# Routing order: tile 3 routed alone ahead of all, and chosen in the turn of the first dense tile

## The chip, the cores and the metric

One Trainium2 chip, one core of it. The metric is device time in microseconds (us) for one execution of the whole kernel; the median of several runs is compared. The engines are TensorE (PE, its weight loads PEld), VectorE (DVE), ScalarE (ACT), GpSimd (POOL) and SyncE (SP, which here only issues DMAs).

## What is computed

One step of a decoder layer: mixing by mLSTM and stick-breaking attention for 1024 prompt rows and 64 sample rows, and then a PEER expert layer. Only the expert layer of the prompt rows matters here:

```python
qry = (xf @ w_query).reshape(T, 8, 2, 128)
sa = einsum('thd,nd->thn', qry[:, :, 0], sub_keys_a)      # 128 keys per half
sb = einsum('thd,nd->thn', qry[:, :, 1], sub_keys_b)
va, ia = top_k(sa, 16); vb, ib = top_k(sb, 16)
cand = va[..., :, None] + vb[..., None, :]                # product keys
top_s, pos = top_k(cand, 16)                              # 16 of 16384 experts per head
gates = softmax(top_s)                                    # 8 heads x 16 = 128 picks a row
out = sum over picks of gate * gelu(expert_u[e] . x) * expert_v[e]
```

## The kernel before

The kernel runs in phases, and a phase begins when all engines have ended the one before. The last two phases are `routing` and `apply`. The 1024 prompt rows are 8 tiles of 128. Tiles 4 to 7 (`D0` to `D1`, "dense") are computed in `apply` by going through all 16384 experts, and need a table of gates `G_d`. Tiles 0 to 3 (`GATHER_TILES`, "gathered") fetch their 128 picks a row; `JOB_TILES = [3, 0, 1, 2]` is the order in which `apply` does so. For tile 3 the picks (`ids`, `pick_gates`) must be there when `apply` begins; for tiles 0 to 2 `routing` only stores the scores (`sc_d`), and `apply` makes the choice itself.

`routing` does three kinds of work:

- **Routing a tile**: DVE sums the squares (`norm_sum`, L2520), ACT takes the root (`norm`, L2443 and L2445), DVE scales and shifts (`norm_scale`, L2526 and L2528), PE transposes (`turn`), ACT and DVE copy the two halves out (`keep_turned`, L2451 and L2536), and PE makes the queries in four groups (`queries`, L2388) and the scores (`score`, L2399), each copied out by ACT. SP loads a 2 MB quarter of `w_query` for each group.
- **Choosing a tile** (`choose`), nearly all on DVE: `STEPS` = 30 pieces (16 of a top-16 over 128 scores, one that forms the candidates, 8 of a top-16 over 50 candidates, 4 that look up the experts' numbers for two heads each, and one for the gates). ACT takes one exponential (L2486).
- **Spreading a dense tile**: in 16 slots, DVE makes one-hot tiles (`hot`, L2548, two instructions), ACT weighs one of them (`gate_a`, L2472, 8 instructions), PE multiplies them (`spread`, L2416), ACT takes the result out (`keep` of the slot before, L2480), and SP stores 2 MB for every fourth slot (L2320).

The three are laid side by side by hand in turns j = -1 to 4 of 16 slots each (`SLOTS`). In each slot every engine's program has its part in a fixed order: on DVE the norm sum, one piece of the choice, the one-hot pair, the norm scale, then more pieces (two in slots 0 to 3, one later), then the copy after the transposes. `CHOSEN` = 13: the choice ends by slot 12, and PE turns the picks of a dense tile in slot 13. `turns[j]` lists the tiles that are routed in turn j; a second tile in a turn begins some slots later. Before, in order:

| turn | routed | chosen | spread |
|---|---|---|---|
| -1 | 4 | - | - |
| 0 | 5, 0 | 4 | - |
| 1 | 6, 1 | 5 | 4 |
| 2 | 7, 2 | 6 | 5 |
| 3 | 3 | 7 | 6 |
| 4 | - | 3 | 7 |

After turn 4 DVE copies the choice of tile 3 into `ids` and `pick_gates` (L2588, L2589). `LAST` is tile 3. Scores of gathered tiles share one buffer, `scores_g`, so a tile's scores overwrite those of the gathered tile before it.

Of the kernel before, what the change touches and what calls it, by code (L numbers as in the profile page):

```python
# [30 lines left out]
NT = SEQ // P  # L31
# [19 lines left out]
D0, D1 = 4, 8  # L51
TD = (D1 - D0) * P
GATHER_TILES = [0, 1, 2, 3]
JOB_TILES = [3, 0, 1, 2]
# [2175 lines left out]
def routing(nc, io, sem, mod_d, x1_d, XT, G_d, hf_d, sc_d, ids, pick_gates, **_):  # L2230
# [5 lines left out]
    ND = D1 - D0  # L2236
    ROUND = 1.5 * 2.0 ** 23
    is_dense = lambda k: D0 <= k < D1


    rest = [k for k in range(NT) if not is_dense(k)]
    turns = {-1: [D0]}
    for j in range(ND):
        n = len(rest)
        turns[j] = [D0 + j + 1] * (j + 1 < ND) + rest[j * n // ND:(j + 1) * n // ND]
    turns[ND] = []
    asked = [k for j in range(-1, ND + 1) for k in turns[j]]
    SLOTS = 16


    STEPS, CHOSEN = 2 * PH + 1 + PH + PH // 2 + 1, 13
# [2 lines left out]

    groups = lambda j: (2, 3, 4, 5) if len(turns[j]) > 2 else (2, 4, 5, 7)
    GS = GATHER_TILES
    LAST = asked[-1]
    assert sorted(asked) == list(range(NT)) and rest == GS and LAST == JOB_TILES[0]
    nth_kept = {k: n for n, k in enumerate([k for k in asked if not is_dense(k)])}
    with ExitStack() as ctx:  # L2260
        sb = lambda n, s, d=F32: ctx.enter_context(nc.sbuf_tensor(n, s, d))
# [9 lines left out]
        c = Choice(sb, "r")  # L2271
# [12 lines left out]
        soft_v, soft_a, made, made_t, kT_set = sem("soft_v"), sem("soft_a"), sem("made"), sem("made_t"), sem("kT_set")  # L2284
        hf_kept, sg_kept = sem("hf_kept"), sem("sg_kept")
# [6 lines left out]
        scores = lambda k: sc[:, (k - D0) % 2] if is_dense(k) else sg  # L2292
# [8 lines left out]
        @block.sync  # L2301
        def _(sp):
            load_rows(sp, gain[:, :], mod_d, 4 * D, False).then_inc(mods_in, 16)
            load_rows(sp, shift[:, :], mod_d, 3 * D, False).then_inc(mods_in, 16)

            def load(i):
                k = asked[i]
                if i >= 2:
                    sp.wait_ge(x_free, i - 1)
                sp.dma_start(xp[:, i % 2, :], x1_d[k * P:(k + 1) * P, :]).then_inc(x_in[i % 2], 16)  # L2310

            def load_query(n):
                if n >= 2:
                    sp.wait_ge(q_out, n - 1)
                sp.dma_start(w_q[:, n % 2, :, :], io["w_query"][0, :, n % NG * 512:(n % NG + 1) * 512].rearrange("(k p) n -> p k n", p=P)).then_inc(wq_in[n % 2], 16)

            def keep(d, quarter):
                q = d * (P // HT) + quarter
                sp.wait_ge(g_kept, d * (P // GT) + (quarter + 1) * HT // GT)
                sp.dma_start(G_d[q], gs[:, q % NS_, :, :]).then_inc(g_stored[q % NS_], 16)  # L2320

            load(0)
            for n, name in enumerate(("sub_keys_a", "sub_keys_b")):
                sp.dma_start(sub_rows[:, n, :], io[name][0]).then_inc(sub_in, 16)
            load_query(0)
            load_query(1)
            load(1)
            for j in range(-1, ND + 1):
                for s in range(SLOTS):
                    for i, k, at in in_turn(j, s):  # L2330
                        if at == 0 and i + 2 < len(asked):
                            load(i + 2)
                        if at == 1 and not is_dense(k):
                            sp.wait_ge(h_d, i + 1)
                            sp.dma_start(hf_d[hf_at(k):hf_at(k) + P, :], hf[:, :]).then_inc(hf_kept, 16)
                        if at in groups(j) and NG * i + groups(j).index(at) + 2 < NG * len(asked):
                            load_query(NG * i + groups(j).index(at) + 2)
                        if at == groups(j)[-1] + 1 and not is_dense(k) and k != LAST:
                            sp.wait_ge(sc_copied, NG * (i + 1))
                            sp.dma_start(sc_d[GS.index(k)], sg[:, :, :]).then_inc(sg_kept, 16)  # L2340
                    if j >= 1 and s % 4 == 3 and s > 3:
                        keep(j - 1, s // 4 - 1)
                if j >= 1:
                    keep(j - 1, P // HT - 1)
            sp.wait_ge(hf_kept, 16 * len(GS))
            sp.wait_ge(sg_kept, 16 * (len(GS) - 1))
            for i in range(NS_):
                sp.wait_ge(g_stored[i], 16 * len(range(i, ND * P // HT, NS_)))
# [13 lines left out]
        def _(pe):  # L2362
# [54 lines left out]
                m.then_inc(g_out, 1)  # L2417

            done = 0
            for j in range(-1, ND + 1):  # L2420
                for s in range(SLOTS):
                    if s == CHOSEN and 0 <= j < ND:
                        turn_picks(j, done)
                    for i, k, at in in_turn(j, s):
                        if at == 1:
                            if j >= 1:
                                pe.wait_ge(kT_set, j)
                            turn(i)
                            done = i + 1
                        if at in groups(j):  # L2430
                            queries(i, k, groups(j).index(at))
                        if at - 1 in groups(j):
                            score(i, k, groups(j).index(at - 1))
                    if j >= 1:
                        spread((j - 1) * SLOTS + s)

        @block.scalar
        def _(act):
# [21 lines left out]
            def copy_scores(i, k, g):  # L2460
                n = NG * i + g
                act.wait_ge(sc_out, n + 1)
                if g == 0 and is_dense(k) and k - D0 >= 2:
                    act.wait_ge(made, k - D0 - 1)
                if g == 0 and not is_dense(k) and nth_kept[k] >= 1:
                    act.wait_ge(sg_kept, 16 * nth_kept[k])
                act.activation(scores(k)[:, 4 * g:4 * g + 4, :], psS[:, :].rearrange("p (j t) -> p j t", t=P), ACT.Copy).then_inc(sc_copied, 1)

            def gate_a(i, d, n):
# [9 lines left out]
                    act.wait_ge(g_stored[q % NS_], 16 * (q // NS_))  # L2479
                act.activation(gs[:, q % NS_, :, t0:t0 + GT], psG[:, i % 2, :, :].rearrange("p t a -> p a t"), ACT.Copy).then_inc(g_kept, 1)  # L2480

            for j in range(-1, ND + 1):
                for s in range(SLOTS):
                    if 0 <= j <= ND and s == CHOSEN - 2:
                        act.wait_ge(soft_v, j + 1)
                        act.activation(c.gates[:, :, :], c.gates[:, :, :], ACT.Exp).then_inc(soft_a, 1)  # L2486
                    for i, k, at in in_turn(j, s):
                        if at == 0:
                            norm(i)
                    if j >= 1:  # L2490
                        gate_a((j - 1) * SLOTS + s, j - 1, s)
                        if s >= 1:
                            keep((j - 1) * SLOTS + s - 1)
                    for i, k, at in in_turn(j, s):
                        if at == 1:
                            keep_turned(i, k)
                        if at in groups(j):
                            copy_queries(i, groups(j).index(at))
                        if at - 1 in groups(j):
                            copy_scores(i, k, groups(j).index(at - 1))  # L2500
                if j >= 1:
                    keep(j * SLOTS - 1)

        @block.vector
        def _(dve):
# [52 lines left out]
                dve.drain()  # L2558
                dve.sem_inc(made, 1)

            for j in range(-1, ND + 1):
                if 0 <= j <= ND:
                    k = D0 + j if j < ND else LAST
                    first = NG * asked.index(k)
                    scores_in = lambda u: dve.wait_ge(sc_copied, first + u // 4 + 1)
                    pieces = choose(dve, c, scores(k), scores_in, soft_v, soft_a, j)
                else:
                    pieces = iter(())
                for s in range(SLOTS):
                    if s == 0 and j >= 1:  # L2570
                        keep_picks(j - 1)
                    for i, k, at in in_turn(j, s):
                        if at == 0:
                            norm_sum(i, k)
                    next(pieces, None)
                    if j >= 1:
                        hot((j - 1) * SLOTS + s, j - 1, s)
                    for i, k, at in in_turn(j, s):
                        if at == 0:
                            norm_scale(i)  # L2580
                    for _ in range(2 if s < STEPS - 2 * CHOSEN else 1):
                        next(pieces, None)
                    for i, k, at in in_turn(j, s):
                        if at == 1:
                            keep_turned(i, k)
                    if s == CHOSEN - 1 and 0 <= j < ND:
                        split()
            dve.tensor_copy(ids[:, 0, :], c.found_i[:, :])  # L2588
            dve.tensor_copy(pick_gates[:, 0, :], c.gates[:, :, :].rearrange("p h k -> p (h k)"))  # L2589


def apply(nc, io, sem, pool_dma_sem, mod_d, x1_d, XT, G_d, hf_d, sc_d, ids, pick_gates, **_):
# [397 lines left out]
```

## Time and profile before

| what | us |
|---|---|
| median of 3 runs | 4078.99 (4075.14 to 4079.21) |
| the profiled execution, its time | 4071.82 |
| the profiled execution, its span | 4069.9 |
| `routing` in it, from the first to the last of its work | 1523 to 2130 |
| PE busy | 3485.9 (86%) |
| DVE busy | 2780.3 (68%) |
| ACT busy | 906.5 (22%) |

Times in the trace count from the start of the span. The share of a whole span is a mean over stages with different limits; what a change in `routing` is worth must be read within those 607 us. In the trace's rows the time in square brackets is the engine's idle time before the instruction, and behind the arrow stands what ended it.

### The profile page before, as it was taken

The numbers are of one execution on the slowest core, as the hardware profiler recorded it, in microseconds if no ns is written. First come the engines' busy times: TensorE is split into PE (matmuls) and PEld (weight loads), VectorE is DVE, ScalarE is ACT, GpSimd is POOL, SyncE is SP. The second block draws the span as 40 slices with busy tenths as digits, with TensorE's granted clock in tenths as the row PEclk, the third lists the DMA queues.
The fourth block names the chain that finished last, engine by engine and source line by source line (L and its number), as shares of the span: only waits on it lengthen the run. The fifth ranks groups of instructions, "written<-read, shape, count | busy, mean of one in ns | idle before, by whom it ended". The sixth has DMA issues, their size and how long they took to land. (4 is left out here: it accounts for less than half of the span.)

```text
span 4069.9 us, 40026 instructions
## 1 busy us (share of the span) xinstructions
PE 3485.9 (86%) x13263; PEld 1955.8 (48%) x13263; DVE 2780.3 (68%) x5242; ACT 906.5 (22%) x1899; POOL 1579.0 (39%) x1396
## 2 busy tenths in 40 slices
PE   7356599995888877888649999999999999999996
PEld 2143255442545547888634444444444444444442
DVE  1133244777456644888975888888897898877777
ACT  0002121100456641355541111101111111111110
POOL 0344200265000000000005766667665676566664
PEclk9667799997699988999869999999999999999998
DMA  7554343498311116566329999999999999999997
GB/s 253 180 153 166 101 157 109 162 385 308 125 44 47 37 25 212 192 244 238 124 100 364 373 378 376 354 375 406 387 369 368 374 392 385 348 401 388 385 372 262
DMA packets 358909, 1060.51 MB, mean 261 GB/s; under 512 B 33408, under 2 KB 92080, under 8 KB 354864
## 3 DMA queue, kind: packets, MB, share of 16 engines
q0 software_dynamic: 183872, 664.90, 43.5%
q1 hardware_dynamic: 174832, 393.05, 26.6%
q8 instruction: 107, 1.75, 0.2%
q14 instruction: 98, 0.80, 0.1%
HBM read 992.26 MB, written 65.31 MB: 260 GB/s over the span
## 5 line engine op out<-in xcount | busy, mean ns | idle before, releaser
L2772 PE MATMUL psH<-XT,e_uT 128*128 128x512 f32 x2048 | 931.0, 596 | 8.9 <-ACT e_uT L2809 6.2
L2785 PE MATMUL psY<-e_v,e_W 128*128 128x512 f32 x2048 | 881.5, 592 | 0.0
L2718 POOL DMA_INDIRECT pick_u<-in_expert_u,ids x512 | 670.6, 1310 | 386.4 <-DVE pick_dot L2886 278.2
L2902 DVE SCALAR_TENSOR_TENSOR acc<-pick_v,pick_w,acc 128x1024 f32<-128x1024 f32 x508 | 652.4, 1284 | 170.0 <-DMA pick_v<-in_expert_v,ids 128.1
L2726 POOL DMA_INDIRECT pick_v<-in_expert_v,ids x512 | 575.5, 1124 | 236.6 <-issue 143.6
L2886 DVE CUSTOM_DVE_ANT_0 e_junk<-pick_u,x_rows 128x1024 bf16<-128x1024 f32 x512 | 624.5, 1220 | 22.3 <-DMA pick_u<-in_expert_u,ids 10.8
L2785 PEld LDWEIGHTS psY<-e_v,e_W 128*128 128x128 f32 x2048 | 389.1, 190 | 489.8 <-issue 489.8
L2772 PEld LDWEIGHTS psH<-XT,e_uT 128*128 128x128 f32 x2048 | 371.1, 191 | 380.8 <-issue 372.6
L756 PE MATMUL ps_p<-w_in_sb,hT 128*128 128x512 f32 x896 | 393.9, 599 | 0.0
L2809 ACT ACTIVATE e_uT<-psU 128x512 f32<-128x512 f32 x256 | 152.3, 596 | 719.5 <-PE psU L2764 678.8
L756 PEld LDWEIGHTS ps_p<-w_in_sb,hT 128*128 128x128 f32 x896 | 170.3, 192 | 206.8 <-issue 206.6
L2416 PE MATMUL psG<-hot_a,hot_b 128*128 128x128 f32 x1024 | 160.3, 322 | 122.6 <-ACT hot_a L2472 122.5
L2695 POOL DMA_DIRECT2D e_scores<-sc_d x3 | 1.8, 601 | 607.0 <-POOLq L103 607.0
L2416 PEld LDWEIGHTS psG<-hot_a,hot_b 128*128 128x128 f32 x1024 | 148.5, 231 | 133.2 <-ACT hot_a L2472 133.2
L2764 PEld LDWEIGHTS psU<-e_ident,e_u 128*128 128x128 f32 x1024 | 129.3, 142 | 156.2 <-issue 134.3
L2352 POOL IOTA number_i<- 128x128 int32 x1 | 0.2, 234 | 513.8 <-POOLq L103 513.8
L726 POOL DMA_INDIRECT room<-in_expert_u,s_ids x64 | 79.6, 1244 | 301.4 <-DVEq L1056 276.3
L2472 ACT ACTIVATE hot_a<-hot_a,kT 128x128 f32<-128x128 f32 x512 | 156.3, 388 | 166.8 <-DVE hot_a L2548 166.6
L2813 ACT ACTIVATE pick_dot<-pick_dot 128x8 f32<-128x8 f32 x64 | 13.2, 206 | 788.0 <-DVE pick_dot L2886 788.0
L2764 PE MATMUL psU<-e_ident,e_u 128*128 128x128 f32 x1024 | 155.4, 275 | 20.2 <-POOLq L2703 19.4
L1564 DVE TENSOR_SCALAR zb<-psZ,sb_bias_sb 128x128 f32<-128x128 f32 (+7 forms) x64 | 52.3, 817 | 147.3 <-PE psZ L1352 145.5
L2388 PE MATMUL r_psQ<-XT,w_query_sb 128*128 128x128 f32 x1024 | 123.3, 284 | 10.9 <-DVE XT L2536 9.4
(573 smaller groups left out, 4231.9 us busy)
## 6 DMA issues: line engine op xcount, KB each, us to landing
w_query_sb<-in_w_query SPq DMA_DIRECT2D x32, 2048.0 KB, 8.1
e_u<-in_expert_u SPq DMA_DIRECT2D x128, 512.0 KB
e_v<-in_expert_v SPq DMA_DIRECT2D x128, 512.0 KB
G_d<-G_stage SPq DMA_DIRECT2D x16, 2048.0 KB, 10.7
e_g<-G_d SPq DMA_DIRECT2D x16, 2048.0 KB
w_ada<-in_w_ada POOLq DMA_DIRECT2D x16, 1024.0 KB, 10.2
h_w_in<-in_w_in SPq DMA_DIRECT2D x7, 2048.0 KB, 9.2
w_in_sb<-in_w_in SPq DMA_DIRECT2D x7, 2048.0 KB, 10.3
```

What stands on the lines that cost most here:

```text
L756: m = pe.matmul(ps_p[s % 4][:, :], hT[:, k, j, :], w[:, n % 2, j, :], start=j == 0, stop=j == KD - 1)
L2388: m = pe.matmul(psQ[:, u * P:(u + 1) * P], w_q[:, n % 2, j, u * P:(u + 1) * P], turned(k, j), start=j == 0, stop=j == KD - 1)
L2416: m = pe.matmul(psG[:, i % 2, t, :], ob[:, i % NO, t, :], oa[:, i % NO, t, :], start=True, stop=True)
L2472: m = act.activation(oa[:, i % NO, t, :], oa[:, i % NO, t, :], ACT.Copy, scale=kT[:, d % 2, 2, n * GT + t:n * GT + t + 1])
L2718: pool.indirect_dma_start(gu[:, i % NGU, :], None, io["expert_u"][0], bass.IndirectOffsetOnAxis(ids[:, q % 2, j:j + 1], 0)).then_inc(pu_in ...
L2726: pool.indirect_dma_start(gv[:, i % NGV, :], None, io["expert_v"][0], bass.IndirectOffsetOnAxis(ids[:, q % 2, j:j + 1], 0)).then_inc(pv_in ...
L2764: t = pe.transpose(psU[:, half, j * P:(j + 1) * P], u[:, a % NU, c * P:(c + 1) * P], ident[:, :])
L2772: m = pe.matmul(psH[a % 2][:, :], uT[:, a % 2, j, :], XT[:, j, :], start=j == 0, stop=j == KD - 1)
L2785: m = pe.matmul(psY[i % NY][:, :], W[:, (b * NBK + t) % NW, k * P:(k + 1) * P], v[:, t, half_cols(half)], start=t == 0, stop=t == NBK - 1)
L2809: act.activation(uT[:, a % 2, 4 * half:4 * half + 4, :], psU[:, half, :].rearrange("p (j e) -> p j e", e=P), ACT.Copy).then_inc(u_kept, 1)
L2886: dve.tensor_tensor_reduce(junk[:, :], gu[:, i % NGU, :], xg[:, :], 1.0, 0.0, ALU.mult, ALU.add, dot[:, i // PB % 2, i % PB:i % PB + 1]).t ...
L2902: dve.scalar_tensor_tensor(out=sums_q, in0=gv[:, i % NGV, :], scalar=wgt[:, m % 2, o:o + 1], in1=sums_q, op0=ALU.mult, op1=ALU.add).then_i ...
```

## The change

Tile 3 is taken out of the list that is laid over the turns and gets a turn of its own, -2, ahead of all. Its choice moves from turn 4 to turn -1, beside the routing of tile 4. The copies into `ids` and `pick_gates` stand at slot 12 of turn -1. Tiles 0, 1 and 2 are now the second tiles of turns 1, 2 and 3:

| turn | routed | chosen | spread |
|---|---|---|---|
| -2 | 3 | - | - |
| -1 | 4 | 3 | - |
| 0 | 5 | 4 | - |
| 1 | 6, 0 | 5 | 4 |
| 2 | 7, 1 | 6 | 5 |
| 3 | 2 | 7 | 6 |
| 4 | - | - | 7 |

```diff
-    rest = [k for k in range(NT) if not is_dense(k)]
-    turns = {-1: [D0]}
+    LAST = JOB_TILES[0]
+    rest = [k for k in range(NT) if not is_dense(k) and k != LAST]
+    turns = {-2: [LAST], -1: [D0]}
     for j in range(ND):
         n = len(rest)
         turns[j] = [D0 + j + 1] * (j + 1 < ND) + rest[j * n // ND:(j + 1) * n // ND]
     turns[ND] = []
-    asked = [k for j in range(-1, ND + 1) for k in turns[j]]
+    asked = [k for j in range(-2, ND + 1) for k in turns[j]]
...
                 if g == 0 and not is_dense(k) and nth_kept[k] >= 1:
-                    act.wait_ge(sg_kept, 16 * nth_kept[k])
+                    if nth_kept[k] == 1:
+                        act.wait_ge(soft_v, 1)
+                    else:
+                        act.wait_ge(sg_kept, 16 * (nth_kept[k] - 1))
...
-                    if 0 <= j <= ND and s == CHOSEN - 2:
-                        act.wait_ge(soft_v, j + 1)
+                    if -1 <= j < ND and s == CHOSEN - 2:
+                        act.wait_ge(soft_v, j + 2)
                         act.activation(c.gates[:, :, :], c.gates[:, :, :], ACT.Exp).then_inc(soft_a, 1)
...
-            for j in range(-1, ND + 1):
-                if 0 <= j <= ND:
-                    k = D0 + j if j < ND else LAST
+            for j in range(-2, ND + 1):
+                if -1 <= j < ND:
+                    k = D0 + j if j >= 0 else LAST
                     first = NG * asked.index(k)
                     scores_in = lambda u: dve.wait_ge(sc_copied, first + u // 4 + 1)
-                    pieces = choose(dve, c, scores(k), scores_in, soft_v, soft_a, j)
+                    pieces = choose(dve, c, scores(k), scores_in, soft_v, soft_a, j + 1)
...
                     if s == CHOSEN - 1 and 0 <= j < ND:
                         split()
-            dve.tensor_copy(ids[:, 0, :], c.found_i[:, :])
-            dve.tensor_copy(pick_gates[:, 0, :], c.gates[:, :, :].rearrange("p h k -> p (h k)"))
+                    if s == CHOSEN - 1 and j == -1:
+                        dve.tensor_copy(ids[:, 0, :], c.found_i[:, :])
+                        dve.tensor_copy(pick_gates[:, 0, :], c.gates[:, :, :].rearrange("p h k -> p (h k)"))
+                        dve.drain()
```

The loops of SP, PE and ACT over the turns begin at -2 too. Three lines are added above the engines' programs, so `hot` is L2551 and the norm sum L2523 in the changed kernel.

Two places where the order changes. The first is DVE at the end of a choice. Before, the first choice is that of tile 4: behind it stand the split of the expert numbers (`ab`), the turned picks (`kT`), the norm sum of the next tile and a piece of the next choice:

```order
L2219 CAST r_found_i<-r_found 128x128
L2221 TENSOR_REDUCE r_gsum<-r_gates 128x8
L2223 RECIPROCAL r_gsum<-r_gsum 128x8
L2225 TENSOR_TENSOR r_gates<-r_gates,r_gsum 128x128
L2553 TENSOR_SCALAR ab<-r_found 128x128
L2555 TENSOR_SCALAR ab<-ab 128x128
L2557 SCALAR_TENSOR_TENSOR ab<-ab,r_found 128x128
L2540 COPY kT<-r_psT 128x384
L2520 ISA hf,r_ssq<-r_x 128x1024
```

In the changed kernel the first choice is that of tile 3, and behind it stand the two copies, the norm sum of tile 5 and the first piece of tile 4's choice, and only then tile 5's norm scale:

```order
L2225 TENSOR_TENSOR r_gates<-r_gates,r_gsum 128x128
L2592 COPY ids<-r_found_i 128x128
L2593 COPY pick_gates<-r_gates 128x128
L2523 ISA hf,r_ssq<-r_x 128x1024
L2523 ISA r_ssq 128x1
L2170 MAX r_va<-scores 128x8
L2172 MAX_INDEX r_ia<-r_va,scores 128x8
L2173 MATCH_REPLACE r_spare<-r_va,scores 128x128
L2175 MAX r_va<-r_spare 128x8
L2177 MAX_INDEX r_ia<-r_va,r_spare 128x8
L2529 SCALAR_TENSOR_TENSOR hf<-r_x,r_rstd,r_gain 128x1024
```

So a whole choice of 30 pieces now stands on DVE between the norm scale of tile 4 and that of tile 5. The second place is DVE at the end of the phase. Before, the one-hot pairs of turn 4 are set apart by pieces of tile 3's choice:

```order
L2548 TENSOR_TENSOR hot_a<-number,kT 128x1024
L2548 TENSOR_TENSOR hot_b<-number,kT 128x1024
L2210 TENSOR_SCALAR r_posf<-r_pos 128x16
L2212 TENSOR_TENSOR r_away<-r_cand_e,r_posf 128x800
L2215 TENSOR_REDUCE r_found<-r_away 128x16
L2210 TENSOR_SCALAR r_posf<-r_pos 128x16
L2212 TENSOR_TENSOR r_away<-r_cand_e,r_posf 128x800
L2215 TENSOR_REDUCE r_found<-r_away 128x16
```

In the changed kernel the 16 pairs of turn 4 follow each other, and the phase ends behind the last:

```order
L2551 TENSOR_TENSOR hot_a<-number,kT 128x1024
L2551 TENSOR_TENSOR hot_b<-number,kT 128x1024
L2551 TENSOR_TENSOR hot_a<-number,kT 128x1024
L2551 TENSOR_TENSOR hot_b<-number,kT 128x1024
L2260 UNCONDITIONAL_BRANCH
```

## Rows read from the trace of the kernel before

**Rows 1.** The page's chain that ended last, by engine.
```profile
PE 43%; DMA 2%; DVE 1%; POOL 1%; issue 0%; DVEq 0%; SPq 0%; ACT 0%; ACTq 0%
```

**Rows 2.** Busy time by stretch (stretch, length, PE, PEld, DVE, ACT, POOL, clock, DMA, GB/s).
```profile
1523.00:1579.00 56.00, 38.34 (x298) 36.70 (x298) 7.97 (x19) 7.15 (x14) 0.60 (x4) 0.81 0.71 245
1579.00:1669.00 90.00, 71.71 (x595) 69.30 (x595) 68.34 (x258) 11.46 (x24) 0.00 (x0) 0.92 0.59 204
...
2017.60:2121.40 103.80, 49.87 (x256) 46.42 (x256) 87.39 (x259) 53.80 (x146) 0.00 (x0) 0.69 0.19 81
```

**Rows 3.** DVE in order of time, end of turn -1 (start, duration, line, operation).
```profile
1551.38 0.29 DVE L2170 MAX8 r_va<-scores 128x8 f32<-128x128 f32 x1 [7.83 <-ACT scores L2467]
...
1578.92 1.28 DVE L2526 SCALAR_TENSOR_TENSOR hf<-r_x,r_rstd,r_gain 128x1024 f32<-128x1024 f32 x1 [25.75 <-ACT r_rstd L2445]
```

**Rows 4.** PE in order of time, tile 5 in turn 0.
```profile
1592.03 8.90 PE L2388 MATMUL r_psQ<-XT,w_query_sb 128*128 128x128 f32 x64 [8.51 <-DVE XT L2536]
...
1628.73 1.16 PE L2399 MATMUL r_psS<-sub_keys_T,qT 128*128 128x128 f32 x8 [0.69 <-ACT qT L2458]
```

**Rows 5.** DVE in order of time, tile 0 within turn 0.
```profile
1615.56 1.23 DVE L2520 CUSTOM_DVE_ANT_0 hf<-r_x 128x1024 f32<-128x1024 f32 x1 [0.18 <-issue]
...
1616.88 0.21 DVE L2170 MAX8 r_ts<-r_cand 128x8 f32<-128x50 f32 x1
...
1621.99 1.28 DVE L2526 SCALAR_TENSOR_TENSOR hf<-r_x,r_rstd,r_gain 128x1024 f32<-128x1024 f32 x1 [3.73 <-ACT r_rstd L2445]
...
1624.71 0.21 DVE L2170 MAX8 r_ts<-r_cand 128x8 f32<-128x50 f32 x1
...
1630.80 0.69 DVE L2536 COPY hT_g<-r_psT 128x512 f32<-128x512 f32 x1 [1.80 <-PE r_psT L2375]
1631.41 0.20 DVE L2170 MAX8 r_ts<-r_cand 128x8 f32<-128x50 f32 x1
```

**Rows 6.** DVE in order of time, from the end of turn 0's choice.
```profile
1656.41 0.23 DVE L2553 TENSOR_SCALAR ab<-r_found 128x128 f32<-128x128 f32 x1
...
1658.76 1.23 DVE L2520 CUSTOM_DVE_ANT_0 hf<-r_x 128x1024 f32<-128x1024 f32 x1 [0.23 <-issue]
...
1661.95 1.23 DVE L2548 TENSOR_TENSOR hot_a<-number,kT 128x1024 f32<-128x1024 f32 x1
1663.09 1.22 DVE L2548 TENSOR_TENSOR hot_b<-number,kT 128x1024 f32<-128x1024 f32 x1
1669.17 1.28 DVE L2526 SCALAR_TENSOR_TENSOR hf<-r_x,r_rstd,r_gain 128x1024 f32<-128x1024 f32 x1 [4.86 <-ACT r_rstd L2445]
```

**Rows 7.** ACT in order of time, end of turn 3 and turn 4.
```profile
2008.88 2.43 ACT L2472 ACTIVATE hot_a<-hot_a,kT 128x128 f32<-128x128 f32 x8
...
2012.12 2.44 ACT L2472 ACTIVATE hot_a<-hot_a,kT 128x128 f32<-128x128 f32 x8
...
2016.70 1.02 ACT L2480 ACTIVATE G_stage<-psG 128x1024 f32<-128x1024 f32 x1 [1.23 <-PE psG L2416]
2017.62 2.43 ACT L2472 ACTIVATE hot_a<-hot_a,kT 128x128 f32<-128x128 f32 x8
...
2120.40 1.02 ACT L2480 ACTIVATE G_stage<-psG 128x1024 f32<-128x1024 f32 x1 [1.24 <-PE psG L2416]
```

**Rows 8.** PE in order of time, spreads at the turn from 3 to 4.
```profile
2014.61 2.05 PE L2416 MATMUL psG<-hot_a,hot_b 128*128 128x128 f32 x16 [1.19 <-ACT hot_a L2472]
...
2025.30 3.67 PE L2416 MATMUL psG<-hot_a,hot_b 128*128 128x128 f32 x16 [3.15 <-ACT hot_a L2472]
```

**Rows 9.** DVE's last copies, and SP's first DMA of the next phase.
```profile
2114.32 0.22 DVE L2588 COPY ids<-r_found_i 128x128 int32<-128x128 int32 x1
...
2130.36 0.32 SPq L183 DMA_DIRECT2D e_gate<-mod_d  x1
```

**Rows 10.** DMA issues between 1900 and 2131 us (count, size, median us to landing).
```profile
G_d<-G_stage SPq DMA_DIRECT2D x10, 2048.0 KB, 6.5
...
hf_d<-hf SPq DMA_DIRECT2D x1, 512.0 KB, 12.4
```

More of the change, by code:

```diff
@@ L2256, in routing @@
     GS = GATHER_TILES
-    LAST = asked[-1]
-    assert sorted(asked) == list(range(NT)) and rest == GS and LAST == JOB_TILES[0]
+    assert sorted(asked) == list(range(NT)) and sorted(rest + [LAST]) == GS
     nth_kept = {k: n for n, k in enumerate([k for k in asked if not is_dense(k)])}
@@ L2419, in _ @@
             done = 0
-            for j in range(-1, ND + 1):
+            for j in range(-2, ND + 1):
                 for s in range(SLOTS):
@@ L2480, in keep @@
                 act.activation(gs[:, q % NS_, :, t0:t0 + GT], psG[:, i % 2, :, :].rearrange("p t a -> p a t"), ACT.Copy).then_inc(g_kept, 1)
-            for j in range(-1, ND + 1):
+            for j in range(-2, ND + 1):
                 for s in range(SLOTS):
-                    if 0 <= j <= ND and s == CHOSEN - 2:
-                        act.wait_ge(soft_v, j + 1)
+                    if -1 <= j < ND and s == CHOSEN - 2:
+                        act.wait_ge(soft_v, j + 2)
                         act.activation(c.gates[:, :, :], c.gates[:, :, :], ACT.Exp).then_inc(soft_a, 1)
@@ L2559, in split @@
                 dve.sem_inc(made, 1)
-            for j in range(-1, ND + 1):
-                if 0 <= j <= ND:
-                    k = D0 + j if j < ND else LAST
+            for j in range(-2, ND + 1):
+                if -1 <= j < ND:
+                    k = D0 + j if j >= 0 else LAST
                     first = NG * asked.index(k)
                     scores_in = lambda u: dve.wait_ge(sc_copied, first + u // 4 + 1)
-                    pieces = choose(dve, c, scores(k), scores_in, soft_v, soft_a, j)
+                    pieces = choose(dve, c, scores(k), scores_in, soft_v, soft_a, j + 1)
                 else:
```

## The prediction

> **What bounds the kernel now.** I read the page's chain first. It is the chain of the phase `apply`, nearly all PE [rows 1], and says nothing of `routing`, because a phase starts only when every engine has left the one before. What `routing` costs is its length, so I cut it at its turns with the busy times by stretch [rows 2] and then read each engine in order of time at the edges of the turns.
>
> The reader is to see three different limits. In turn -1, the first 56 us, DVE works for 8 us; PE makes the queries of tile 4. In turn 0, 90 us, DVE (68.3) and PE (71.7) are about as busy as each other, and neither is full. In turn 4, 103.8 us, DVE is busy for 87.4 (and the gaps between its short instructions take most of the rest), ACT for 53.8, PE for 49.9 at a granted clock of 0.69 [rows 2]. So turn 4 is DVE's: it chooses tile 3 and makes the one-hot pairs in between, and ACT and PE wait for it. What ends the phase is the last evacuation on ACT at 2120.40 + 1.02 = 2121.42 [rows 7] and the store behind it; the next phase's first DMA is issued at 2130.36 [rows 9], 8.9 us later.
>
> The question is then what a choice costs where it goes, against what it costs where it is.
>
> **What the change takes away: the choice in turn 4.** Without it DVE only makes 16 pairs. A pair takes 1661.95 to 1664.31, 2.36 us [rows 6]. ACT needs more than that: weighing 8 columns and one evacuation repeat every 2012.12 - 2008.88 = 3.24 us where nothing makes ACT wait [rows 7]. So turn 4 becomes ACT's. Its first slot has no evacuation; an evacuation takes 2017.62 - 2016.70 = 0.92, so the slot is 3.24 - 0.92 = 2.32. Then 14 slots of 3.24 are 45.36. The last slot with both evacuations is what turn 3's shows, 2012.12 to 2017.72, 5.60. Together 53.3 us against 2121.42 - 2017.62 = 103.8: **50.5 us are saved**. The store behind it stays 8.9 us: each quarter of `G_d` would now be issued every 4 x 3.24 = 13.0 us, lands after 6.5 in the median [rows 10], and has three buffers.
>
> **What it adds: a turn on DVE.** Turn -2 is the old turn -1 with tile 3 for tile 4: 56 us with the same instructions, and turn 1, 2 and 3 have the same shape as before (a gathered tile beside a dense one in 1 and 2, one gathered tile in 3). Only turn 0 has changed and turn -1 is new. I measure from norm scale to norm scale on DVE, since all else in a turn hangs on that. Before, turn 0 goes from 1578.92 [rows 3] to 1669.17 [rows 6], **90.25 us**.
>
> In the changed kernel turns -1 and 0 have one routed tile and one choice each. The price of that is read off the old turn 0: from the norm scale to the end of the choice, 1578.92 to 1656.41, 77.49 us [rows 3, 6], less what tile 0 put between on DVE. That is [rows 5] the norm sum, 1616.88 - 1615.38 = 1.50; the norm scale with its wait, 1624.71 - 1618.26 = 6.45; the copy with its wait, 1631.41 - 1629.00 = 2.41. Together 10.36, so **67.13 us** for each of the two turns. DVE doesn't wait within them: the scores that it chooses from were ready before.
>
> - Turn -1 ends with the two copies, 0.22 each [rows 9], and a drain: 0.45. Then the norm sum of tile 5 and one piece, 1658.76 to 1661.95 with 0.23 ahead of it [rows 6]: 3.42. ACT has had nothing to do for long, so the root is ready. Turn -1: 67.13 + 0.45 + 3.42 = 71.0.
> - Turn 0 ends as it did: split, turned picks, norm sum, piece, one-hot pair, 1656.41 to 1664.31, 7.90 [rows 6]. Before, DVE then waited 4.86 us for ACT, which was still copying tile 0's scores; that wait is gone. Turn 0: 67.13 + 7.90 = 75.0.
>
> The sum is 146.0 against 90.25: **55.8 us are added** ahead of turn 1. Everything from turn 1's norm scale on hangs on DVE's copy and one-hot pairs, so it moves by that as a whole.
>
> **PE is no cover.** Tile 4's routing on PE ends within 1629.89 - 1578.92 = 51.0 us of its norm scale [rows 3, 4], and tile 5's hf comes only 71 us after it, because DVE's program has the whole choice in between. PE idles some 20 us in each of the two turns. The moved choice is therefore paid almost whole: 55.8 of 67.1. In turn 4 it was paid at 50.5, because there ACT's 53.3 us lay under the same stretch. The old turn 0 hid tile 0's routing on PE under tile 4's choice; the new one has nothing there, and the new turn -1 wins nothing from the DVE wait of 25.75 us [rows 3], since only one piece stands ahead of it.
>
> **What costs nothing.** The store of tile 3's hf (`hf_d`) now stands in turn -2, and tile 4's norm sum waits for it. Such a store lands in 12.4 us [rows 10]; the norm sum has the 25.75 us of idle time before the norm scale as its cover. What it takes from the `w_query` loads is bounded by a quarter of a 2 MB transfer, 6.5 / 4 = 1.6 us, at most, and nothing at least; I take 0. ACT's new wait for `soft_v` ahead of tile 0's scores is met a turn earlier. SP's `sc_d` store of tile 2 in turn 3 stands between two `G_d` stores; it waits only for scores that ACT has then copied.
>
> **Sum.** 55.8 - 50.5 = **+5.3 us**. The profiled execution took 4071.82 (span 4069.9), so its like would take 4077.1. The median of the runs is 7.2 above the profiled one: 4078.99 + 5.3 = **4084.3**. That is 0.13% more, below the 0.2% (8 us) that a measurement of this kernel can tell from no change.
>
> **The unknown: TensorE's clock in turn 4.** No stretch of before has 16 spreads at ACT's pace. With 1.19 us of idle time before it a spread took 2.05 us, the higher level; with 3.15 us before it, 3.67, the lower level of 1.2 GHz [rows 8]. At ACT's pace the idle time is 3.24 - 2.05 = 1.19, the first row's, so I take 2.05. If the lower level held all turn, PE would set the pace: 15 x (3.67 - 3.24) = 6.5 us more.
>
> The Trainium skill speaks against me here (TensorE: Matmul & The Clock Gate, section "HAM oscillation — how this bites in real kernels"): short bursts of small products with waits in between fall back to half the clock again and again. By it the sum would be +11.8 instead of +5.3; the two rows agree with it for the longer wait alone.
>
> **Rivals.**
> - *PE stays at 1.2 GHz in turn 4*: +11.8, 4090.8. For it: 0.69 over the old turn 4 [rows 2]. Against: the waits there were DVE's, and at 3.67 a slot PE would have no idle time left. 0.17.
> - *A dependency of the front that I priced at nothing comes in* (the `w_query` loads at 1.6, PE's slower clock after 20 us of idle time at the start of turns 0 and 1 reaching ACT and so the next norm): decides from 3 us on, +8.3 and more, 4087.3 to 4091. Against: tile 5's scores are needed on DVE 20 us after PE has made them. 0.10.
> - *The shift is partly absorbed*: if waits like the 4.86 us one [rows 6] at the starts of turns 2 and 3 were also ones of work that isn't shifted, 9.7 us would come back: -4.4, 4074.6. Against: PE and ACT there work on tiles that DVE handed them in that same turn. 0.07.
> - *Faster: the choice is hidden under tile 4's queries*, as the change's words have it. That needs the next tile's norm scale ahead of the rest of the choice, so that both turns last PE's 51 us: 102 - 90.25 = +11.8 in front, and -38.7 in all, 4040.3. It decides as soon as turn -1 is shorter than 60 us or so. Against: the order of DVE's program. 0.04.
> - *Forecast*: 0.62.
>
> **How the numbers follow.** The forecast's own range is the sum with 0 to 3 us for the unknown at each side, 4081 to 4088, and the medians themselves scatter by 4 us. For 8 in 10 it goes down to 4078 (towards the absorbed shift) and up to 4093 (the low clock with a microsecond or two). Within 0.2%: the forecast's most and the absorbed shift, 0.66. Slower by over 0.2%: the two slower rivals, 0.27. Faster: the hidden choice and a little of the absorbed shift, 0.07.
>
> **What would show it.** Right: turn 4's weighings 3.24 us apart with ACT never waiting for DVE, from first weighing to last evacuation 53 us; norm scales of tiles 4, 5 and 6 71 and 75 us apart, DVE without a wait between; turn 1's norm scale without a wait, 56 us later than before. Wrong: a turn -1 near 51 us, spreads of 3.6 us in turn 4, or turns 1 to 3 of another length than before.

## The result and the profile after

| | before | after |
|---|---|---|
| median of 32 runs | 4072.61 (4064.43 to 4085.30) | 4079.05 (4070.10 to 4088.77) |
| ratio to before | | 1.0015 (1.0009 to 1.0021) |
| profiled execution, span | 4069.9 | 4076.6 |
| `routing`, SP's first DMA of it to its first of `apply` | 607.56 | 615.92 |

The changed kernel is slower by 0.15%, 6 us; 5.3 were forecast. Single runs scatter by up to 13 us around the median, so the parts are best read from `routing` alone. It grew by 8.36 us, 3 more than forecast. That the time came closer to the forecast than the phase did is luck: it rests on some 2 us outside `routing` that nobody forecast. The forecast of 4084.3 for the time itself is 5 us too high, because the median of 3 runs that it started from (4078.99) was 6.4 above that of 32.

The busy time by stretch of the changed kernel, cut at its turns: -2, -1, 0, 4 and the last store (the columns are those of [rows 2]):

```profile
1528.30:1584.30 56.00, 38.28 (x298) 36.65 (x298) 7.89 (x18) 7.35 (x14) 0.79 (x4) 0.81 0.71 253
1584.30:1655.20 70.90, 36.84 (x296) 35.58 (x296) 60.77 (x249) 5.98 (x12) 0.00 (x0) 0.78 0.43 151
1655.20:1730.90 75.70, 38.20 (x299) 36.54 (x299) 64.11 (x254) 7.20 (x17) 0.00 (x0) 0.75 0.34 119
...
2080.30:2135.30 55.00, 35.36 (x256) 32.50 (x256) 32.13 (x28) 52.21 (x145) 0.00 (x0) 0.94 0.36 153
2135.30:2144.30 9.00, 0.00 (x0) 0.00 (x0) 0.00 (x0) 0.07 (x1) 0.00 (x0) 0.56 0.55 233
```

The old turn 0 of 90 us [rows 2] has become two stretches of 70.9 and 75.7 us, in each of which DVE is busy for over 60 us and PE for 37 to 38. Turn 4 has fallen from 103.8 us with DVE at 87.4 [rows 2] to 55.0 with ACT at 52.2.

DVE in order of time, from the norm scale of tile 4 to that of tile 6; it answers to [rows 3, 6]:

```profile
1584.32 1.28 DVE L2529 SCALAR_TENSOR_TENSOR hf<-r_x,r_rstd,r_gain 128x1024 f32<-128x1024 f32 x1 [25.75 <-ACT r_rstd L2445]
...
1651.41 0.23 DVE L2592 COPY ids<-r_found_i 128x128 int32<-128x128 int32 x1
1651.55 0.22 DVE L2593 COPY pick_gates<-r_gates 128x128 f32<-128x128 f32 x1
1651.98 1.22 DVE L2523 CUSTOM_DVE_ANT_0 hf<-r_x 128x1024 f32<-128x1024 f32 x1 [0.21 <-issue]
...
1655.23 1.28 DVE L2529 SCALAR_TENSOR_TENSOR hf<-r_x,r_rstd,r_gain 128x1024 f32<-128x1024 f32 x1
...
1724.44 0.56 DVE L2543 COPY kT<-r_psT 128x384 f32<-128x384 f32 x1 [1.02 <-PE r_psT L2408]
...
1730.87 1.29 DVE L2529 SCALAR_TENSOR_TENSOR hf<-r_x,r_rstd,r_gain 128x1024 f32<-128x1024 f32 x1
```

No wait for a root stands at 1655.23 or 1730.87; the 4.86 us of [rows 6] are gone. PE is the one that waits, here for tile 5:

```profile
1657.88 1.97 PE L2375 MATMUL r_psT<-r_ident,hf 128*128 128x128 f32 x8 [22.59 <-DVE hf L2531]
```

ACT at the edge of turns 3 and 4 and at the end, which answers to [rows 7]:

```profile
2079.38 1.02 ACT L2483 ACTIVATE G_stage<-psG 128x1024 f32<-128x1024 f32 x1 [1.24 <-PE psG L2416]
2080.30 4.77 ACT L2475 ACTIVATE hot_a<-hot_a,kT 128x128 f32<-128x128 f32 x16
2086.60 1.02 ACT L2483 ACTIVATE G_stage<-psG 128x1024 f32<-128x1024 f32 x1 [1.53 <-PE psG L2416]
2087.52 2.43 ACT L2475 ACTIVATE hot_a<-hot_a,kT 128x128 f32<-128x128 f32 x8
...
2090.76 2.44 ACT L2475 ACTIVATE hot_a<-hot_a,kT 128x128 f32<-128x128 f32 x8
...
2134.25 1.02 ACT L2483 ACTIVATE G_stage<-psG 128x1024 f32<-128x1024 f32 x1 [1.24 <-PE psG L2416]
```

The pitch is 2090.76 - 2087.52 = 3.24 us, and ACT never waits for DVE. Within the turn it waits once for PE, 1.53 us. PE's rows at that place say why (they answer to [rows 8]):

```profile
2077.30 2.05 PE L2416 MATMUL psG<-hot_a,hot_b 128*128 128x128 f32 x16 [1.19 <-ACT hot_a L2475]
2082.79 6.63 PE L2416 MATMUL psG<-hot_a,hot_b 128*128 128x128 f32 x32 [3.44 <-ACT hot_a L2475]
2090.01 2.05 PE L2416 MATMUL psG<-hot_a,hot_b 128*128 128x128 f32 x16 [0.59 <-ACT hot_a L2475]
2093.25 2.05 PE L2416 MATMUL psG<-hot_a,hot_b 128*128 128x128 f32 x16 [1.19 <-ACT hot_a L2475]
```

After 3.44 us without work two spreads take 6.63 us together; all others of the turn take 2.05. The granted clock (the column before the last two) was 0.50 over the slow two and 1.00 over the rest of the turn, the lower and the higher of its two levels:

```profile
2081.85:2088.68 6.83, 5.89 (x27) 5.89 (x28) 2.07 (x2) 5.29 (x17) 0.00 (x0) 0.50 0.64 269
2088.70:2134.20 45.50, 29.43 (x231) 26.59 (x229) 28.59 (x25) 44.32 (x123) 0.00 (x0) 1.00 0.33 139
```

Put together, with each length taken from norm scale to norm scale (turn -2 from the phase's first DMA; turns 3 and 4 at the first weighing):

| | before | forecast | after |
|---|---|---|---|
| first turn (tile 4, or tile 3 alone) | 56.1 | 56 | 56.0 |
| turn -1 | - | 71.0 | 70.9 |
| turn 0 | 90.25 | 75.0 | 75.6 |
| turn 1 | 120.0 | same | 120.5 |
| turn 2 | 119.8 | same | 120.2 |
| turn 3 | 108.7 | same | 108.7 |
| turn 4 | 103.8 | 53.3 | 55.0 |
| last store | 8.9 | 8.9 | 9.0 |

### The profile page after: what moved, and what is told of

The parts are those of the page before. It is cut to its first block and busy times, and to the rows that moved or that the text cites. A ratio compares the mean times of both kernels' runs of the same rounds, so it can differ in the third digit from the quotient of the medians.

```text
span 4076.6 us, 40027 instructions
## 1 busy us (share of the span) xinstructions
PE 3472.3 (85%) x13263; PEld 1947.9 (48%) x13263; DVE 2780.7 (68%) x5242; ACT 904.9 (22%) x1899; POOL 1567.2 (38%) x1396
## 5 line engine op out<-in xcount | busy, mean ns | idle before, releaser
L2723 POOL DMA_INDIRECT pick_u<-in_expert_u,ids x512 | 660.9, 1291 | 380.3 <-DVE pick_dot L2891 268.4
L2416 PE MATMUL psG<-hot_a,hot_b 128*128 128x128 f32 x1024 | 147.4, 304 | 95.1 <-ACT hot_a L2475 95.0
L2416 PEld LDWEIGHTS psG<-hot_a,hot_b 128*128 128x128 f32 x1024 | 136.4, 215 | 105.0 <-ACT hot_a L2475 105.0
L2475 ACT ACTIVATE hot_a<-hot_a,kT 128x128 f32<-128x128 f32 x512 | 156.3, 393 | 120.2 <-DVE hot_a L2551 119.9
```

The lines of the kernel that those rows point to most:

```text
L2416: m = pe.matmul(psG[:, i % 2, t, :], ob[:, i % NO, t, :], oa[:, i % NO, t, :], start=True, stop=True)
L2475: m = act.activation(oa[:, i % NO, t, :], oa[:, i % NO, t, :], ACT.Copy, scale=kT[:, d % 2, 2, n * GT + t:n * GT + t + 1])
L2723: pool.indirect_dma_start(gu[:, i % NGU, :], None, io["expert_u"][0], bass.IndirectOffsetOnAxis(ids[:, q % 2, j:j + 1], 0)).then_inc(pu_in ...
```

## The experiments

Each was compared with before on the same chip; "phase" is `routing` in its own profile, measured as above. Two profiles of the changed kernel differ by 1.2 us in it. The first three runs below the repeated change leave out work (the choice of tile 3, or half of the weighing), so they are measurements and not versions to use.

| run | ratio to before | phase us |
|---|---|---|
| change, repeated | 1.0009 (1.0000 to 1.0017) | 617.2 |
| before without the choice in turn 4 | 0.9862 (0.9847 to 0.9877) | 557.0 |
| change without the choice in turn -1 | 0.9957 (0.9943 to 0.9970) | 588.9 |
| change, half of the weighing in turn 4 | 0.9966 (0.9954 to 0.9978) | 600.0 |
| change, 10 pieces early | 0.9980 (0.9970 to 0.9991) | 601.5 |
| before, 10 pieces early | 1.0000 (0.9991 to 1.0009) | 605.2 |
| change, late evacuation | 0.9994 (0.9986 to 1.0003) | 610.1 |
| change, gathered tiles back in turns 0 to 2 | 1.0023 (1.0010 to 1.0036) | 618.7 |
| change, both edits | 0.9949 (0.9937 to 0.9962) | 595.5 |
| the same, repeated | 0.9962 (0.9948 to 0.9976) | 595.8 |
| before, both edits | 0.9975 (0.9964 to 0.9985) | 603.7 |

**What the choice cost in turn 4.** On the kernel before:

```diff
-                if 0 <= j <= ND:
-                    k = D0 + j if j < ND else LAST
+                if 0 <= j < ND:
+                    k = D0 + j
```

and the same bound for ACT's exponential.

> The kernel before with the choice of tile 3 left out of turn 4 (the first job then fetches the picks of tile 7). It prices what the moved choice cost where it was. My theory: turn 4 becomes ScalarE's, 16 slots of 3.24 us, so it falls from 103.8 us to 53 to 55 us and the phase from 607.6 to 557 to 559 us: 49 to 50.5 us less, some 1.2% of the whole. Rival (the choice is all on the path): its whole 67 us go, phase near 540 us. Rival (spreads fall to the lower TensorE clock): 3.6 us a slot, turn 4 near 60 us.

The phase fell by 50.6 us. ACT in that run, at the edge of turns 3 and 4 and at the end:

```profile
2022.43 1.02 ACT L2480 ACTIVATE G_stage<-psG 128x1024 f32<-128x1024 f32 x1 [1.24 <-PE psG L2416]
2023.35 4.76 ACT L2472 ACTIVATE hot_a<-hot_a,kT 128x128 f32<-128x128 f32 x16
...
2075.65 1.02 ACT L2480 ACTIVATE G_stage<-psG 128x1024 f32<-128x1024 f32 x1 [1.24 <-PE psG L2416]
```

From 2023.35 to 2076.67 are 53.3 us: the forecast's figure exactly, because here no spread was slow. PE stood without work for the same 3.44 us as in the changed kernel, and went on at the higher level:

```profile
2025.83 2.05 PE L2416 MATMUL psG<-hot_a,hot_b 128*128 128x128 f32 x16 [3.44 <-ACT hot_a L2472]
2028.17 2.05 PE L2416 MATMUL psG<-hot_a,hot_b 128*128 128x128 f32 x16 [0.28 <-ACT hot_a L2472]
```

The granted clock was 1.00 over the whole turn. The runs' ratio says 56 us less (50 to 62), which holds the 50.6.

**What it costs in turn -1.** On the changed kernel:

```diff
-                if -1 <= j < ND:
-                    k = D0 + j if j >= 0 else LAST
+                if 0 <= j < ND:
+                    k = D0 + j
```

The copies into `ids` stand at the end again, where they take tile 7's choice, and ACT's exponential and its wait for `soft_v` ahead of tile 0's scores go.

> The changed kernel with the choice of tile 3 left out of turn -1 (the first job fetches the picks of tile 7). It prices the choice where it now stands, and against the run without the choice in turn 4 it prices the tile's own turn alone, since both leave the same work out. My theory: without it turn -1 (norm scale to norm scale) lasts as long as TensorE's queries and the copies of scores, 52 to 53 us instead of 70.9, so 18 us less than the changed kernel (phase 597 to 598 us), and about 39 us more than the run without the choice in turn 4. Rival (the choice is hidden under tile 4's queries): no change against the changed kernel, 616 us. Rival (VectorE sets the turn alone and nothing covers it): 67 us less, 549 us.

The phase is 27.0 us below the changed kernel's, not 18, and 31.9 above the run without the choice in turn 4, not 39. DVE in that run:

```profile
1580.90 1.28 DVE L2527 SCALAR_TENSOR_TENSOR hf<-r_x,r_rstd,r_gain 128x1024 f32<-128x1024 f32 x1 [32.61 <-ACT r_rstd L2445]
...
1585.54 0.69 DVE L2537 COPY XT<-r_psT 128x512 f32<-128x512 f32 x1 [2.06 <-PE r_psT L2375]
...
1625.70 1.28 DVE L2527 SCALAR_TENSOR_TENSOR hf<-r_x,r_rstd,r_gain 128x1024 f32<-128x1024 f32 x1 [25.74 <-ACT r_rstd L2445]
```

Turn -1 lasts 44.8 us. I had taken PE's time from the old turn 0, in which PE waits 8.51 us for `XT` [rows 4] behind five pieces of the choice; here the copy comes at 1585.54, and that wait has gone with the choice. So the choice costs in two ways there: it lengthens the turn beyond PE, and it holds up PE within it.

The two runs leave out the same work and differ in the order alone. That splits the change in three: taking the choice out of turn 4, -50.6; the turn for tile 3 alone, with tile 0's routing out of turn 0, +31.9; putting the choice into turn -1, +27.0. Together +8.3. Of the 31.9, 1.7 are turn 4's: it took 55.0 us in this run, with slow spreads, and 53.3 in the other.

**Who sets the pace of turn 4.** On the changed kernel:

```diff
-                for t in range(GT):
+                for t in range(GT if d < ND - 1 else GT // 2):
```

> The changed kernel in which ScalarE weighs 4 of the 8 columns of every slot in turn 4 (the other 4 stay unweighed). It asks who sets the pace of turn 4. My theory: ScalarE does, at 8 x 0.29 + 0.92 = 3.24 us a slot; with 4 weighings it needs 2.1 us and VectorE's pair of 2.3 us is next, so turn 4 falls from 55 us to 37 to 40 us, the phase by 15 to 18 us. Rival (the store of 2 MB for every fourth slot, or TensorE, sets the pace): less than 5 us.

Turn 4 fell from 55.0 to 38.1 us, the phase by 16.0. ACT and DVE in that turn:

```profile
2089.39 1.27 ACT L2475 ACTIVATE hot_a<-hot_a,kT 128x128 f32<-128x128 f32 x4
2090.56 1.01 ACT L2483 ACTIVATE G_stage<-psG 128x1024 f32<-128x1024 f32 x1
...
2093.71 1.27 ACT L2475 ACTIVATE hot_a<-hot_a,kT 128x128 f32<-128x128 f32 x4
```

```profile
2090.96 1.22 DVE L2551 TENSOR_TENSOR hot_a<-number,kT 128x1024 f32<-128x1024 f32 x1
2092.09 1.22 DVE L2551 TENSOR_TENSOR hot_b<-number,kT 128x1024 f32<-128x1024 f32 x1
2093.23 1.22 DVE L2551 TENSOR_TENSOR hot_a<-number,kT 128x1024 f32<-128x1024 f32 x1
```

Two slots take ACT 2093.71 - 2089.39 = 4.32, 2.16 each; a pair takes DVE 2.27 without a gap, and its lead over ACT lasted to the end of the turn. So ACT was the limit at 3.24 us a slot. DVE's pairs, PE's spreads (2.05) and the stores of 2 MB all keep up with less than 2.3.

**Is it DVE's order that makes the front dear?** The 25.75 us of waiting ahead of tile 4's norm scale are filled with pieces of tile 3's choice whose scores are there by then:

```diff
-                    next(pieces, None)
+                    for _ in range(10 if j == -1 and s == 0 else 1):
+                        next(pieces, None)
```

> The changed kernel with 10 pieces of tile 3's choice instead of 1 ahead of tile 4's norm scale, in the 25.75 us in which VectorE waited there. My theory (the front is paid because VectorE's program holds the choice between two norm scales, while it idles just ahead): 9 pieces of 1.85 us leave turn -1, 16.7 us, which falls from 70.9 to 53 to 55 us with TensorE at its end nearly the bound; turn -2 stays 56 to 57. Phase 616 to about 600 us, 10 us less than the kernel before: faster than both, by 0.4% and 0.2%. Rival (TensorE's routing is the bound of the front, so nothing is won): phase 616.

The phase fell by 14.4 us to 601.5, and the kernel is faster than before by 0.2%. The two norm scales:

```profile
1583.60 1.28 DVE L2529 SCALAR_TENSOR_TENSOR hf<-r_x,r_rstd,r_gain 128x1024 f32<-128x1024 f32 x1
...
1639.98 1.28 DVE L2529 SCALAR_TENSOR_TENSOR hf<-r_x,r_rstd,r_gain 128x1024 f32<-128x1024 f32 x1
```

They stand 56.4 us apart, not 53 to 55: 14.5 of the 16.7 us came back. The rest is a wait of the gates' sum for the exponential (L2489), which ACT's program has behind all of tile 4's copies:

```profile
1635.15 0.29 DVE L2221 TENSOR_REDUCE r_gsum<-r_gates 128x8 f32<-128x128 f32 x1 [2.27 <-ACT r_gates L2489]
```

The same reordering on the kernel before, with as many fewer pieces later in turn 0:

```diff
-                    next(pieces, None)
+                    for _ in range(10 if j == 0 and s == 0 else 1):
+                        next(pieces, None)
```

> The kernel before with the same reordering as in the run with the pieces early: 10 pieces of the first choice, there tile 4's in turn 0, ahead of the norm scale, and as many fewer later in the turn. My theory: old turn 0 has two tiles to route and TensorE is nearly its bound (71.7 us busy in 90), so what VectorE wins mostly becomes a wait: turn 0 falls from 90.3 to 87 to 89 us, the phase from 607.6 to 604 to 606. Rival (VectorE bounds both orders alike): the phase falls by the 14 us that it fell in the changed kernel, to 593, and the old order stays ahead of the new by 8 us.

The phase fell by 2.4 us, 1.7 of them in turn 0 (88.6 us), and the time by nothing that can be told. The waits of DVE in turn 0 of that run (in all, times, longest):

```profile
DVE hf L2526 <- ACT r_rstd L2445: 15.5, 2, 10.2
DVE kT L2540 <- PE r_psT L2408: 9.8, 1, 9.8
```

Before, these waits were 8.6 us (the roots of tiles 0 and 6) and 0.7. So the time won became waits for ACT's root and for PE's picks, which stand behind tile 0's queries. The old front is bound by PE, the new one by DVE.

**The 1.7 us at the start of turn 4.** ACT's evacuation of a turn's last spread moves behind the next turn's first weighing:

```diff
-                        if s >= 1:
+                        if s >= 1 or j >= 2:
                             keep((j - 1) * SLOTS + s - 1)
...
-                if j >= 1:
+                if j == ND:
                     keep(j * SLOTS - 1)
```

> The changed kernel in which ScalarE takes the last evacuation of a turn behind the first weighing of the next instead of ahead of it. It asks what the 1.7 us are by which turn 4 missed 53.3. My theory: the empty stretch of 3.4 us on TensorE at the edge of turns 3 and 4 is what drops its clock for the next two spreads (6.63 us for two, and a wait of 1.53 on ScalarE); with the new order no gap is longer than 1.2 us, all 16 spreads take 2.05, and turn 4 loses 2.5 to 3 us. Phase 612 to 613.5 us. Rival (the clock falls there anyway, from the long waits in turn 3): two spreads stay slow, less than 1.5 us won.

PE in that run at the same place:

```profile
2065.84 2.30 PE L2416 MATMUL psG<-hot_a,hot_b 128*128 128x128 f32 x16
2069.08 2.05 PE L2416 MATMUL psG<-hot_a,hot_b 128*128 128x128 f32 x16 [0.94 <-ACT hot_a L2475]
2072.32 2.05 PE L2416 MATMUL psG<-hot_a,hot_b 128*128 128x128 f32 x16 [1.19 <-ACT hot_a L2475]
```

No gap beyond 1.2 us and no slow spread in turn 4. The three other runs with this edit show the same at this place, so the rival is out: without the gap the clock doesn't fall there. But the gap alone isn't the cause either. Eight runs have the 3.44 us at this place; in six the next spread was slow (3.4 to 3.8 us), and in two it took 2.05. One is the run without the choice in turn 4, the other the kernel before itself, in a row that stands between the two of [rows 8]:

```profile
2020.10 2.05 PE L2416 MATMUL psG<-hot_a,hot_b 128*128 128x128 f32 x16 [3.44 <-ACT hot_a L2472]
```

What decides between the two outcomes isn't shown. Both runs without the fall are of the old order, but a third run of that order, with 10 pieces early, had the fall.

Turns 3 and 4 together lost 2.9 us, as expected. What I had not expected are the 1.7 us that turns 1 and 2 lose each (118.8 and 118.5 us): the root of the next tile no longer stands behind an evacuation on ACT, and DVE's wait for it at the start of turn 2 is 4.62 us instead of 6.41. Phase -5.9, against 2.5 to 3 expected.

**Tile 0 out of turn 0.** `rest[j * n // ND:(j + 1) * n // ND]` becomes `rest[j:j + 1]` in the changed kernel:

> The changed kernel with the gathered tiles moved back to where they were: tile 0 second in turn 0, 1 in turn 1, 2 in turn 2, none in turn 3. It tells whether the change lost time by taking tile 0 out of turn 0, where TensorE now idles. My theory: turn 0 is then 90 us again instead of 75.6 (14.6 us more), turn 3 loses a norm sum, norm scale and copy on VectorE with the wait for the root, 11 us, so the phase is 2 to 5 us longer than the changed kernel's, 618 to 621. Rival (turn 0 has room for a tile on TensorE and so takes it for nothing): 11 us less, 605.

Turn 0 took 90.4 us again, and the phase was 2.7 us longer than the changed kernel's (1.5 longer than its repetition's). With single waits of 17 and 23 us on PE in turns -1 and 0, a tile more in turn 0 still cost 14.8 us, since it brings 10.4 us of DVE work and waits and then makes ACT late. Where tile 0 goes hardly matters: its place in turn 0 costs 14.8 us there, and turns 2 and 3 together, with a tile less, give 11.4 back.

**Both edits, on either order.**

> Both edits on the changed kernel: 10 pieces ahead of tile 4's norm scale, and the last evacuation of a turn behind the first weighing of the next. My theory: they touch different turns and add: 14.4 us by the first, 2.5 to 3 by the second, phase 598.5 to 599.5 us, 8 to 9 less than the kernel before, 0.2% faster than it. Rival (the second is no gain): phase 601 to 602.

> The changed kernel with both edits once more, unchanged. Its runs came out 21 us below before while its phase was 12 us shorter. My theory: the phase is 595 to 596 us again and the rest was scatter of the runs, so 10 to 16 us below before here. Rival (the last phase gains too, by something that the first profile doesn't show): 20 us again.

The phase was 595.5 and 595.8 us, 12 less than before. That beats the sum that I had written (598.5 to 599.5) by the 3 us that the late evacuation gave in turns 1 and 2. In time the two comparisons gave 0.51% and 0.38% less than before, 21 and 15.5 us. The phases alone give 12; the second interval (10 to 21 us) holds that, the first (15 to 26) doesn't, and the last phase of either profile, 1937 us, shows no gain that could fill the gap, which stays open. Among the versions that do all of the work it is the fastest, and it is faster than both kernels beyond the noise.

> The same two edits (10 pieces early, last evacuation behind the next weighing) on the order of before. It asks whether the changed order is the better one once both have them. My theory: turn 4 stays VectorE's at 103.8 us, turn 0 gives 2.4, the edges of turns 1, 2 and 3 give some 1.7 us each; phase 600 to 602 us, so 5 to 6 us more than the changed order with both (595.5). Rival (the two edits are worth as much in either order): 607.6 less the 20.5 that they gave the changed order, 587.

The old order with both came to 603.7 us and 0.25% below before: 2 us worse than I had said, and 8 us behind the changed order with the same edits. So the change turns out well once the front is filled.

**The last phase.** In the first two profiles `apply` took 1939.5 us before and 1932.4 after, 7.2 less, though nothing in it was changed.

> The changed kernel itself once more. Its profile showed a last phase 7 us shorter than that of before, beside a routing phase 8.4 us longer. My theory: that is scatter of the last phase and has nothing to do with the order; routing 615 to 617 us again, the last phase anywhere in 1932 to 1943 as in the other runs, the time 5 to 9 us above before. Rival (the last phase is shorter because of the change): 1932 again, and the time 1 us above.

It took 1935.9 here. The nine profiles of the changed order lie between 1932.4 and 1943.2, the four of the old one between 1937.7 and 1944.0: scatter of this size explains the 7.2 us, though a difference of some 3 us between the orders isn't excluded. The time came out 3.7 us above before (0 to 7), below the 5 to 9 that I had expected, beside a phase 9.6 us longer. In both comparisons the time grew by less than the phase (6 against 8.4 and 3.7 against 9.6), and why isn't known. The change costs 0.1 to 0.15%.

## Why the prediction was right

- **Turn 4 becomes ACT's at 3.24 us a slot**: right, shown by the pitch after and by halving the weighing. The saving was 48.8 us instead of 50.5. The term that was mis-sized is the first slots: I took PE's idle time as 1.19 us throughout and overlooked that a turn ends with two evacuations in a row, which leaves PE 3.44 us without work. Two spreads then ran at the lower clock and held ACT for 1.53. This term wasn't to be had from the rows of before: after the same gap the spread there took 2.05, and the run without the choice in turn 4 had its 53.3 us. Six of the eight runs with the gap had the slow spread.
- **The low-clock rival**: false. At ACT's pace the spreads stayed at 2.05 us with 1.19 us between them, after the two slow ones, for the 14 slots left of the turn (granted clock 1.00). The section "HAM oscillation — how this bites in real kernels" of the Trainium skill (TensorE: Matmul & The Clock Gate) describes bursts of some 2 us with waits of 3 to 5 us between them. In this case that is like the edge of the turn (3.44 us), where six of eight runs agree with it, and not like the slots within it.
- **71.0 and 75.0 us for turns -1 and 0**: 70.9 and 75.6. The 0.6 is the wait for the turned picks, 1.02 us against 0.67, and gaps between DVE's instructions.
- **Turns 1 to 3 move as a whole**: right to 0.5 and 0.45 us in turns 1 and 2. The run of this order without the choice in turn -1 doesn't have them (120.0 and 119.8 us), so they don't come from the place of the tiles; what they are wasn't tried.
- **"The moved choice is paid almost whole: 55.8 of 67.1"**: the number stands, the reading of it doesn't. 55.8 is the price of the solo turn *and* the choice. The runs give 31.9 for the first and 27.0 for the second. The choice is 24 us cheaper in turn -1 than in turn 4; what loses it is that tile 3 needs a turn of its own, in which DVE works 8 us of 56, and that turn 0 is only 14.6 us shorter for losing a tile. "PE is no cover" and PE's 51.0 us hold for the order as it is, but part of these 51.0 is PE's wait of 8.5 us behind pieces of the choice: without them turn -1 takes 44.8.
- **The hidden-choice rival** failed by the order of DVE's program, as argued; filling the wait ahead of it brought 14.4 us.
- **The store of hf ahead of tile 4's norm sum**: the profile shows DVE waiting 5.9 us for it at 1550.39, under the 25.75 us that it waits anyway. It cost nothing.

## What to carry to other kernels

Price a move at both ends by the engine that is next in line, not by the length of the moved work: the choice of 67 us was worth 50.6 where it stood (ACT was next) and 27.0 where it went (PE was next), and the turn opened for it cost the difference and more. Where a program in a fixed order waits just ahead of a long piece of work, look whether the piece's inputs are already there; letting it start in the wait turned a phase 8.4 us longer than before into one 6 us shorter. And look at edges of loops apart from their middle: a double evacuation at each edge made the next tile's root late, and at the last one PE lost its clock in most runs.

## What was not expected of the hardware

A gap on TensorE of 1.19 us between spreads of 2.05 us left the granted clock at its higher level for 14 and more slots in a row. A gap of 3.44 us at one and the same place of the program was followed by a fall to the lower level in six runs of eight: in the changed kernel the next two spreads took 6.63 us together instead of some 4, and ACT waited 1.53 us for them. In the kernel before and in the run without the choice in turn 4 the level stayed, the next spread took 2.05 us, and ACT didn't wait. So the length of a gap doesn't decide alone, and one trace isn't enough to price it; a gap of 1.19 us at this place was followed by no fall in any of four runs.
